# Attention denominators from one sum of both key blocks, pooling read out by two engines in five banks, and a new order of slots

**Profile.** How to read it: one execution, slowest core, us unless ns; L and a number is a source line. 1 busy time by engine, 2 the same in 40 slices (tenths; PEclk the granted TensorE clock), 3 DMA queues, 4 the chain that set the end, 5 groups by cost and what they waited for, 6 DMA issues and landing times.

```text
span 1985.0 us, 27527 instructions; the slowest of 8 cores (1974.7 to 1985.0 us)
## 1 busy us (share of the span) xinstructions
PE 1902.8 (96%) x9946; PEld 860.3 (43%) x9946; DVE 598.1 (30%) x879; ACT 620.7 (31%) x1050; POOL 436.7 (22%) x416
## 2 busy tenths in 40 slices
PE   5899999999999899999999999999999999999998
PEld 2434444444443343444444444444444444444443
DVE  4153525234252426132142142132133123113202
ACT  2364545445454444220410410311311311221221
POOL 1443031230300000410600510420420330240240
PEclk9999999999999999999999999999999999999999
DMA  9927475483843193746736646656556555563451
GB/s 179 221 70 137 112 171 96 117 148 86 192 86 128 53 292 145 275 170 212 254 137 246 221 161 229 215 189 215 189 193 221 203 212 183 212 219 149 148 192 43
DMA packets 45698, 343.52 MB, mean 173 GB/s; under 512 B 4352, under 2 KB 4352, under 8 KB 25856
## 3 DMA queue, kind: packets, MB, share of 16 engines
q1 hardware_dynamic: 36480, 306.81, 44.5%
q0 software_dynamic: 9088, 34.95, 11.5%
HBM read 322.16 MB, written 75.50 MB: 200 GB/s over the span
## 4 chain that ended last, share of the span: by engine, by line
PE 86%; DMA 4%; ACT 4%; DVE 3%; issue 3%; POOL 0%; SPq 0%; ACTq 0%; DVEq 0%; POOLq 0%
PE ps L292 53%; PE ps L504 22%; PE ps L468 5%; DMA wA<-w_in 3%; PE ps L418 2%; PE ps L380 1%; DMA XZ<-xT_own 1%; ACT HID L673 1%; PE ps L409 1%; PE ps L478 1%; DVE XZ L837 1%; PE ps L352 1%; ACT HID L679 1%; ACT HID L687 1%; ACT HID L685 0%
## 5 line engine op out<-in xcount | busy, mean ns | idle before, releaser
L292 PE MATMUL ps<-UTT,wA 128*128 128x512 bf16 x3776 | 832.5, 380 | 14.6 <-DMA wA<-w_in 5.8
L292 PEld LDWEIGHTS ps<-UTT,wA 128*128 128x128 bf16 x3776 | 366.6, 98 | 466.5 <-issue 35.8
L1164 POOL TENSOR_TENSOR HID<-UTT 128x512 bf16<-128x512 f32 x256 | 280.8, 1101 | 951.6 <-ACT UTT L815 951.6
L504 PE MATMUL ps<-wA,HID 128*128 128x512 bf16 x2048 | 447.9, 379 | 0.0
L815 ACT ACTIVATE UTT<-ps 128x512 f32<-128x512 f32 x256 | 152.9, 597 | 638.8 <-PE ps L292 633.4
L504 PEld LDWEIGHTS ps<-wA,HID 128*128 128x128 bf16 x2048 | 199.2, 98 | 235.0
L292 PE MATMUL ps<-wA,UTT 128*128 128x512 bf16 (+1 forms) x768 | 155.0, 351 | 20.9 <-DVE XZ L837 8.4
L885 DVE TENSOR_TENSOR G<-ps,G 128x512 bf16<-128x512 f32 x56 | 38.7, 691 | 283.6 <-PE ps L292 283.6
L863 DVE TENSOR_TENSOR HID<-HID 128x1024 bf16<-128x1024 bf16 x62 | 44.9, 724 | 243.7 <-ACT HID L673 243.6
L468 PE MATMUL ps<-wA,QO 128*128 128x512 bf16 x512 | 113.8, 379 | 4.3 <-DVE QO L902 3.4
L697 ACT ACTIVATE G<-ps 128x512 bf16<-128x512 f32 x128 | 75.2, 597 | 129.2 <-PE ps L292 129.1
(11 more groups left out here) (108 smaller groups left out, 1202.3 us busy)
## 6 DMA issues: line engine op xcount, KB each, us to landing
wA<-w_up_bf SPq DMA_DIRECT2D x32, 2048.0 KB, 9.3
wA<-w_dn_bf SPq DMA_DIRECT2D x32, 2048.0 KB, 7.8
XZ<-xT_own SPq DMA_DIRECT2D x32, 512.0 KB, 7.7
gates_s<-G SPq DMA_DIRECT2D x16, 1024.0 KB, 12.6
XZ<-x_own SPq DMA_DIRECT2D x8, 2048.0 KB, 10.0
wA<-w_comb SPq DMA_DIRECT2D x8, 2048.0 KB, 15.4
wA<-w_out_bf SPq DMA_DIRECT2D x8, 2048.0 KB, 9.8
out<-XZ SPq DMA_DIRECT2D x32, 512.0 KB, 10.9
```

The lines of the kernel that those rows point to most:

```text
L292: ins = e.matmul(out, lhsT=lhs(kc), rhs=rhs(kc), start=(kc == 0), stop=(kc == nk - 1))
L504: ins = e.matmul(bank(bk), lhsT=HID[:, kh * 16 + kc, b * 128:(b + 1) * 128], rhs=w[:, kc, :], start=(kh == 0 and kc == 0), stop=(kh == 1 a ...
L1164: e.tensor_tensor(out=HID[:, c, :], in0=rtmp[:, c % 4, :], in1=rtmp[:, c % 4, :], op=ALU.mult).then_inc(g_sq, 1)
```

**Starting point.**

| what | value |
|---|---|
| time, median of the runs | 1985.23 us (1984.74 to 2084.72) |
| profiled execution: its time, span of its slowest core | 1986.61 us, 1985.0 us |
| busy: TensorE, VectorE, ScalarE, GpSimd | 1902.8, 598.1, 620.7, 436.7 us |
| the chain that ended last: TensorE, DMA, ScalarE, VectorE, issue | 86, 4, 4, 3, 3% |
| first matmul, first score matmul of tile 0 | 19.6 us, 110.0 us |
| VectorE product of 128x1024 bf16 (L863) | 0.724 us, 62 of them |

**Reference program.**

```python
u = rms_norm(h, norm_mix_g)
z_pool, z_q, z_k, z_v, z_gp, z_ga = split(u @ w_in)       # 1024 | 1024 | 256 | 256 | 1024 | 1024
pooled = multiscale_pool(z_pool)        # per group of 256 channels: causal mean over 2/4/8/16 tokens, minus the token
y_pool = (einsum("blgc,gcd->blgd", pooled, pool_w) * pool_scale) @ w_pool_br
# attention in blocks of 128 queries; keys: 16 meta tokens, previous block, own block (masked)
p = exp(s - m)                          # s = q k / 8 + bias
probs = p / (sum(p, axis=-1) + exp(sink - m))
o = probs @ v
h = h + (sigmoid(z_gp) * y_pool + sigmoid(z_ga) * (o @ w_attn_br)) @ w_out
h = h + square(relu(rms_norm(h) @ w_up)) @ w_down
```

**Patch.** The masked probabilities of the previous and the own block are added on VectorE (`add_keys`, into the buffer PS, which takes the place of gfin), and `values` multiplies the sum with ones once, where it multiplied each block. The copies of v are shared by ScalarE and VectorE. The pooling groups all come behind the slots, in banks 2, 3, 4, 1, 0, and four of them are read out by either engine. The gates use 8 banks (6 in the last tile), not 5. The folding products leave the slots of the tile before the last and alternate with its gates, in banks 6 and 7, read out by VectorE alone. At the start, the first z group waits for its chunks of UTT one by one, the halo's sums and z groups come later, and the DMAs have a new order: the last piece of w_in is issued behind the tables.

```diff
 SLOT = (((("z", 0), ("q", 0)), (("z", 1),)),
         ((("q", 1), ("z", 2)), (("q", 2),)),
         ((("z", 3), ("v", 0)), (("z", 4), ("r", 0))),
-        ((("z", 5), ("q", 3)), ()),
-        ((("z", 6), ("q", 4)), (("z", 7), ("v", 1))),
-        ((("k", 0), ("q", 5)), ()),
-        ((("k", 1), ("v", 2)), (("q", 6),)),
-        ((("v", 3), ("p", 0)), (("q", 7), ("p", 1), ("p", 2))))
+        ((("q", 3), ("z", 5)), ()),
+        ((("q", 4), ("z", 6)), (("v", 1), ("z", 7))),
+        ((("q", 5), ("k", 0)), ()),
+        ((("q", 6), ("v", 2)), (("k", 1),)),
+        ((("q", 7), ("v", 3)), ()))
...
-SLOT_C = tuple(((("c", 2 * i), ("q", i)),
-                (("z", i),) + more + (("c", 2 * i + 1),))
...
+P_BANK = (2, 3, 4, 1, 0, 2, 1, 3)
+P_ACT, P_DVE = (0, 3, 5, 6), (1, 2, 4, 7)
...
+                for kc in range(8):
+                    if t == 0 and j == 0:
+                        e.wait_ge(v_uT, kc + 1)
...
                 for back in (1, 0):
-                    for out in (6, 7, 5):
+                    for hh in range(2):
...
+                for kvh in range(4):
+                    p, r = divmod(kvh, 2)
+                    ins = e.matmul(bank(5)[32 * kvh:32 * kvh + 32, :], lhsT=ones[:, 0:32],
+                                   rhs=PS[:, p, r * 512:(r + 1) * 512], start=False, stop=True,
...
                     for c in range(16):
                         gate_group(t + 1, c)
+                        if t + 1 == nt - 1:
+                            cb_group(c, 6 + c % 2)
...
+            def add_keys(n):
+
+                e.wait_ge(v_mc, n + 1)
+                if n >= 2:
+                    e.wait_ge(p_pv, (n - 2) // 2 + 1)
+                e.tensor_tensor(out=PS[:, n % 2, :], in0=pt(2 * n), in1=pt(2 * n + 1), op=ALU.add).then_inc(v_ps, 1)
...
                 for i, (first, rest) in enumerate(slots_of(t)):
                     mul_prev(t, i)
-                    mul_cur(t, i)
                     for g in first:
                         evict(g)
+                    mul_cur(t, i)
                     if i > 0 and i % 2 == 0:
                         attn_out(t, i // 2 - 1)
+                    for g in rest:
+                        evict(g)
                     if i % 2 == 0:
                         mul_meta(t, i // 2)
-                    for g in rest:
-                        evict(g)
+                    add_keys(8 * t + i)
...
+                if i == len(PIECES) - 1:
+                    square_sums(1)
+                    e.wait_ge(d_tc, 16)
                 e.dma_start(out=wA[:, off:off + n], in_=win_d[:, off:off + n], max_dma_last_dim=8192).then_inc(d_w[i], 16)
```

More of the change, by code:

```diff
@@ L64 @@
+SLOT0 = tuple((first, tuple(g for g in rest if g[0] != "r") + ((("r", 0),) if i == 5 else ()))
+              for i, (first, rest) in enumerate(SLOT))
+U_SLOT0 = {6: (0, 1)}
+SLOT_N = tuple((first, tuple(g for g in rest if g[0] != "r")) for first, rest in SLOT)
 _AYO = [("a", i) for i in range(8)] + [("y", i) for i in range(8)] + [("o", i) for i in range(8)]
 LAST = tuple(((_AYO[3 * i], _AYO[3 * i + 1]), (_AYO[3 * i + 2],)) for i in range(8))
-BANK = {(kind, j): 1 if kind in "qvr" else 0 for kind in "zqvkr" for j in range(8)}
@@ L68 @@
-P_BANK = (0, 2, 3, 4, 0, 1, 2, 3)
-BANK.update({("p", c): P_BANK[c] for c in range(8)})
-BANK.update({("c", n): n % 2 for n in range(16)})
+BANK = {(kind, j): 1 if kind in "qr" or (kind == "v" and j < 2) else 0 for kind in "zqvkr" for j in range(8)}
+P_BANK = (2, 3, 4, 1, 0, 2, 1, 3)
+P_ACT, P_DVE = (0, 3, 5, 6), (1, 2, 4, 7)
 BANK.update({g: i % 2 for i, g in enumerate(_AYO)})
 def slots_of(t):
-    return SLOT0 if t == 0 else LAST if t == NT - 1 else SLOT_C if t == NT - 2 else SLOT
-FIRST = (("r", 0), ("r", "h"),
[1 row of a table removed]
+    return SLOT0 if t == 0 else LAST if t == NT - 1 else SLOT_N if t == NT - 2 else SLOT
@@ L83 @@
 FIRST_BANK = {g: n % 6 for n, g in enumerate(FIRST)}
-Z_FIRST = (0, 2, 4, 6, "h0", 1, 3, 5, 7, "h1")
+Z_FIRST = (0, 2, 4, 6, 1, 3, 5, 7, "h0", "h1")
 def build_program(nt=NT):
@@ L152, in build_program @@
     cbs = [sqj, HF[:, 14336:15360]]
+    pwst = HF[:, 13312:15360].bitcast(F32)
+    PS = gfin[:].bitcast(BF16).rearrange("p (a n) -> p a n", a=2)
     acc = ub[:, 0, :].bitcast(F32)
@@ L255, in norm_no, with gate_bank @@
             return 0 if t == 0 else t + 1
-        def pool_bank(t, c):
-            return P_BANK[c] if 0 < t < nt - 1 else (2, 3, 4, 0, 1, 2, 3, 4)[c]
+        def gate_bank(t, c):
+            return c % 8 if t < nt - 1 else c % 6
         def uT_count(t):
@@ L317, in z_group @@
                 else:
-                    e.wait_ge(v_uT, 8 * (j // 4 + 1) if t == 0 else uT_count(t))
+                    if t > 0 or j > 0:
+                        e.wait_ge(v_uT, 8 * (j // 4 + 1) if t == 0 else uT_count(t))
                     lhs = lambda kc: UTT[:, t % 2, kc, (j // 2) * 128:(j // 2 + 1) * 128]
                 take(bk)
-                group(bank(bk), 8, lhs, lambda kc: wz[:, half, kc, :], p_z)
+                for kc in range(8):
+                    if t == 0 and j == 0:
+                        e.wait_ge(v_uT, kc + 1)
+                    ins = e.matmul(bank(bk), lhsT=lhs(kc), rhs=wz[:, half, kc, :], start=(kc == 0), stop=(kc == 7))
+                ins.then_inc(p_z, 1)
                 freed[bk] = (v_z, z_count(t, j))
@@ L337, in v_group @@
                 group(bank(bk)[:, 0:256], 8, lambda kc: UTT[:, t % 2, kc, b * 128:(b + 1) * 128], lambda kc: wv[:, kc, :], p_v)
-                freed[bk] = (a_v, 4 * t + b + 1)
+                freed[bk] = (a_v, 2 * t + b + 1) if b < 2 else (v_vb, 2 * t + b - 1)
             def pool_group(t, c):
-                bk = pool_bank(t, c)
+                bk = P_BANK[c]
                 g = c // 2
@@ L354, in pool_group @@
                 ins.then_inc(p_pl, 1)
-                freed[bk] = (v_pl if c % 2 == 0 else a_pl, 4 * t + c // 2 + 1)
+                freed[bk] = (a_pl, 4 * t + P_ACT.index(c) + 1) if c in P_ACT else (v_pl, 4 * t + P_DVE.index(c) + 1)
             def gate_group(t, c):
-                bk = c % 5
+                bk = gate_bank(t, c)
                 if t == 0 and c % 4 == 0:
@@ L402, in values @@
                 e.wait_ge(v_mp, 2 * nb + 2)
-                e.wait_ge(v_mc, 2 * nb + 2)
+                e.wait_ge(v_ps, 2 * nb + 2)
                 e.wait_ge(v_v, 9)
-                e.wait_ge(a_v, 4 * (t + 1))
+                e.wait_ge(a_v, 2 * (t + 1))
+                e.wait_ge(v_vb, 2 * (t + 1))
                 for bk in (5, 6, 7):
@@ L412, in values @@
                 for back in (1, 0):
-                    for out in (6, 7, 5):
+                    for hh in range(2):
                         for kvh in range(4):
                             p, r = divmod(kvh, 2)
[L416 to L420, removed]
+                            v0 = kvh * 64 + 32 * hh
+                            e.matmul(bank(6 + hh)[32 * kvh:32 * kvh + 32, :], lhsT=Vr[:, kslot(B - back), v0:v0 + 32],
+                                     rhs=pt(4 * nb + 2 * p + 1 - back)[:, r * 512:(r + 1) * 512], start=False,
+                                     stop=(back == 0), tile_position=(0, 32 * kvh), skip_group_check=True)
+                for kvh in range(4):
+                    p, r = divmod(kvh, 2)
+                    ins = e.matmul(bank(5)[32 * kvh:32 * kvh + 32, :], lhsT=ones[:, 0:32],
+                                   rhs=PS[:, p, r * 512:(r + 1) * 512], start=False, stop=True,
+                                   tile_position=(0, 32 * kvh), skip_group_check=True)
                 ins.then_inc(p_pv, 1)
@@ L512, in _ @@
             mean_squares(0, fb["r", 0])
-            mean_squares(1, fb["r", "h"])
             e.wait_ge(d_w[0], 16)
-            for j in Z_FIRST[:5]:
+            for j in Z_FIRST[:4]:
                 z_group(0, j, fb["z", j])
             e.wait_ge(d_w[1], 16)
-            for j in Z_FIRST[5:]:
+            for j in Z_FIRST[4:]:
+                if j == 5:
+                    mean_squares(1, fb["r", "h"])
                 z_group(0, j, fb["z", j])
@@ L550, in _ @@
             for c in range(16):
-                if c == 12:
-                    mean_squares(norm_no(1), 6)
+                if c == 9:
+                    mean_squares(norm_no(1), 7)
                 gate_group(0, c)
@@ L656, in pooled @@
                 e.wait_ge(p_pl, 8 * t + c + 1)
-                if t > 0 and c == 1:
+                if t > 0 and c == P_ACT[0]:
                     e.wait_ge(d_ps, 16 * t)
-                e.activation(out=PL[:, c, :], in_=bank(pool_bank(t, c)), func=AF.Copy).then_inc(a_pl, 1)
+                e.activation(out=PL[:, c, :], in_=bank(P_BANK[c]), func=AF.Copy).then_inc(a_pl, 1)
             def exp_meta(t, b, bk):
@@ L738, in _ @@
                 q_copy(0, c, FIRST_BANK["q", c])
-            for b in range(TB):
+            for b in range(2):
                 v_copy(0, b, FIRST_BANK["v", b])
-            for c in (1, 3, 5, 7):
+            for c in P_ACT:
```

(98 more changed lines are left out.)

56 lines of the change are left out of this document (13 added, 43 removed), and 2 rows, old and new, of the table FIRST.

**Predicted.** The prediction took TensorE to set the time in the attention stretch, busy 18.8 to 20 of every 20 us. It summed 1985.2 - 7 - 5 - 2 - 1 to about 1970 us, range 1960 to 1982.

**Outcome.** The edit saved 1.0% of the run time.

The changed kernel takes 0.9896 of the time of the one before (95% interval 0.9874 to 0.9919). Its executions lie at 1962.1 to 1966.0 us, before at about 1985, so it is some 20.6 us faster.

The account below looks back on a forecast made before the run.

Parts of the forecast that it names:

- four terms of the sum: Gains subtracted from 1985.2 us: denominators 7, folds 5, start 2, new order of evictions on VectorE 1.
- the denominators: In values, one group of ones products per call instead of two: 32 x 0.22 = 7.0 us off TensorE's stream.
- the start: Before the first scores: chunkwise waits save most of 3.2 us on UTT, w_in's 5.8 mostly move; 2 us gained.
- way to the other side: Late last weights piece stalls TensorE 8 us, additions delay 20 z copies by 0.7 us each, gain 7: about 1993 us.
- they should stay off the path: The 64 VectorE additions, 46 us in all, were to be hidden: VectorE about half idle, slot of about 8 us.
- The folds give back 5 us: Pooling-weight folds moved from the slots of the tile before the last to between gates: estimated 5 us gained.
- mostly move: At the start, the 5.8 us wait on w_in should mostly move, its last piece starting only after the tables land.
- The new order takes perhaps 1 us of the waits for z: VectorE's new order of evictions takes perhaps 1 us of 12.4 us of waits for z copies; fuller VectorE may undo it.

**Why the time came out near the forecast, for other reasons.**

**The cause of the gain.** The kernel became 1.04% faster (1985 to 1964 us, ratio 0.9896), and the main cause is two moved lines on VectorE: the first read-outs of a slot now stand between the two products of the probabilities with their tables, and the second ones ahead of the meta product. Put alone into the kernel before, this order gave a ratio of 0.9922, some 15 of the 20.6 us; taken alone out of the changed kernel, it cost 7 us, more than any other part. In the kernel before, a middle tile fell from 84.6 to 83.2 us, tile 6 from 101.8 to 95.5, TensorE's waits for the copies of z from 12.4 to 4.3 us, and those for the folds of the pooling weights from 5.5 to 1.3. In the old order VectorE held a finished bank behind two products that were themselves waiting for ScalarE's exponentials, and TensorE needed that bank for its next z group: in the first slot of a tile it waited 0.70 us for it, and with the new order not at all. The Trainium skill says in "PSUM — Partial Sum Buffer", under "Engine vs sequencer instructions", that the queues of ScalarE and VectorE are strictly first in, first out. The trace agrees: in that slot the read-out of a group that was complete at 277.63 us began at 279.56, behind the second product.

**Range and direction** were right: 1970 us was forecast, 1960 to 1982, and 1964 measured. But the closeness is luck, by errors that cancel. Of the four terms of the sum, two had the wrong sign in this kernel (the denominators, 7 us of gain forecast and 10 us of loss measured; the start, 2 us of gain and some 2 us of loss), and the order on VectorE, counted at 1 us, and the new lists and banks, not counted at all, made up for them. The forecast's way to the other side was also summed wrongly: by its own terms it is 1985.2 + 8 + 14 - 7 = 2000 us, not 1993. And TensorE, said to be busy for 18.8 to 20 of every 20 us, was busy for 17.7 to 20 between 120 and 600 us, which left more waits to take away than was said.

**"The denominators give 7.0 us": the length was right, the effect in this kernel had the wrong sign.** The forecast took 32 groups of 0.22 us off TensorE's stream and called the 46 us of additions hidden, as VectorE was half idle. In the kernel before, the sum alone did about that: 83.8 us per middle tile instead of 84.6. In the changed kernel, taking the sum out made it 10 us faster (ratio 0.9844 instead of 0.9896). The step that failed is "they should stay off the path", argued from an average. At the end of a tile VectorE is not half idle: in the 10 us around the pooling it was busy 8.8. The change also moved all eight pooling groups there, behind the additions of slots 6 and 7. A pooling group then waited 1.06 us for its bank, and behind that stretch the granted clock fell in some tiles, which made the tile another 1.6 us longer, on most cores two or three times. With the sum in the first three blocks of a tile and ones in the fourth, a middle tile took 81.2 us, less than the 81.8 with no sum at all: the additions cost nothing elsewhere. "TensorE: Matmul & The Clock Gate" in the Trainium skill, under "What's actually happening", puts the gate's level down to how busy the array has recently been; the rows agree in part. Each fall stood behind a stretch with pauses (7.98 us busy of 10), but the same place of the next tile had 7.70 us busy and no fall, and with the old slots and banks put back it was busy 8.0 us on core 0, and no core had a fall in tiles 0 to 5. What decides it stays open.

**"The folds give back 5 us": right in the tile, unseen in the time, and its row misread.** Putting the folds back into the slots made tile 6 5.0 us longer (96.3 instead of 91.3), yet the ratio stayed at 0.9900. The other half of that tile's 10.5 us gain is the order on VectorE, which alone took 6.3 us off it with the folds in their old place. The forecast had read the 5.5 us of waits for the folds as the price of that place; the order alone brought them to 1.3 us. In the new place 4.0 us of such waits came back on the slowest core, and the tile took 88.9 to 94.8 us by core, where it took 96.3 on every core with the folds in the slots.

**"2 us for the start": wrong.** The first score came at 105.9 us, 3.0 later than before (about 2 over all kernels with either start). TensorE's first z group did start 5.5 us earlier, 20.1 instead of 25.6 us. But the last piece of the weights, held back until a table had landed, cost 10 us: with it issued right behind the others the first score came at 95.8 us and the time was 1954 us. The forecast had named this piece, and as the strongest way to the other side even sized its stall at 8 us, but in its sum it let the wait "mostly move", at no cost. The piece stood on the path: the chain had 15.0 us of table, then 12.0 us of piece.

**"The new order takes perhaps 1 us of the waits for z": the mechanism was named, its size was 7 to 15 times too small.** The forecast had the row, 12.4 us of waits for z, and took a twelfth of it. The order alone gave some 15 us, more than the whole row, because late read-outs also delayed tile 6, where VectorE reads out the folds (6.3 us, 1.6 of them a low clock that five of eight cores had there), and the last tile's slots (1.9 us).

**The new lists of slots and the banks**, the largest part of the diff, brought nothing that the time shows: with all of them put back the ratio was 0.9888. They gain 2.7 us in tile 0 and lose it again at the ends of the tiles. That is so only together with the sum. Without it they pay: with the new order on VectorE and no sum, a middle tile took 83.2 us with the old lists and banks and 81.8 with the new ones (and the shared copies of v). The parts do not add: the order on VectorE is worth 15 us in the kernel before and 7 in the changed one.

**What to carry to other kernels.**

An engine that works off its queue in order should read out a finished bank before it starts anything that waits for a third engine; look for the row in which it idles ahead of a product while TensorE waits for a copy that stands behind it. Charge new work on a half-idle engine to the place where it stands, not to the average, and look above all at the ends of stages, where the read-outs crowd. Count a DMA that is held back until another has landed in series with it: here the piece paid its whole 12.0 us behind the table.

**What was not expected of the hardware.**

A pause of about 2 us in all, within 10 us (0.33, 1.06 and 0.63 us ahead of three groups), was followed by a stretch of 10 us with a mean granted clock of 0.83 and cost 1.6 us more, nearly as much as the pauses. It came on no fixed tile: on cores 3 and 5 in tile 3, on the other six in tile 2, and on six of the eight again in tile 5, with the same work, though the middle tiles otherwise repeat to 0.4 us. Nor do more pauses bring it for certain: TensorE of core 0 was busy 7.70 us of 10 at the same place of tile 3 and kept the full clock. What decides in which tile it falls was not tried.
